# A mixture-of-experts step with the expert loop rebuilt: one weight ring, a swapped gather, split gated outputs

## The diff under test

All expert weights go through one ring of four units of 4 MB (two experts, 16 KB a partition row each), loaded in the order of use. A partition's row now holds 2 neighbouring rows of `w1`, or 4 of `w2`, so one row of 16 KB is contiguous in memory; the normalised tokens and the activated values are permuted to match. A unit is released once, after its last product. The gather has `place` as the stationary operand and the tokens as the moving one, and its result is then transposed. The spread uses a matrix `back` of zeros and ones in float32r; the gate is multiplied into the outputs, which are split in a high and a low part, with one product for each. The biases are stacked as high and low parts for one float32r product. The second product and the spread of a pair run one pair later: within a period TensorE does the whole first product of pair n, with the spread of pair n-2 and the gather of pair n+1 between its parts, and then the second product of pair n-1. VectorE prepares the bias parts before the experts start.

```diff
 
-        w1_ring = sb("w1_ring", [P, 4, 2, 2 * F])
-        w1_ring_at = nc.sbuf_base - 4 * 4 * 2 * 2 * F
-        w2_ring = sb("w2_ring", [P, 4, 2, 2, D])
-        w2_ring_at = nc.sbuf_base - 4 * 4 * 4 * D
+        ring = sb("ring", [P, UNITS, 2, CHUNK])
+        ring_at = nc.sbuf_base - 4 * UNITS * 2 * CHUNK
+        back_half = 2 * 2 * CHUNK
...
-            def load_w1(pair, k, n):
-                if n is not None:
-                    sp.wait_ge(w1_used, n * KD + k - 3)
-                nc.sync.dma_start(w1_ring[:, k % 4], exp_w1[0][bass.ds(pair * 2, 2), k * P:(k + 1) * P, :]
-                                  .rearrange("e p n -> p e n")).then_inc(w1_landed[k % 4], 16)
-
-            def load_w2(pair, s):
+            def load_w1(pair, kk, e, slot):
+                rows = exp_w1[0][bass.ds(pair * 2 + e, 1), kk * 2 * P:(kk + 1) * 2 * P, :]
+                nc.sync.dma_start(ring[:, slot, e, :],
+                                  rows.rearrange("e (p j) n -> p (e j n)", j=2)).then_inc(landed[slot], 16)
+
+            def load_w2(pair, kk, e, slot):
+                rows = exp_w2[0][bass.ds(pair * 2 + e, 1), kk * 4 * P:(kk + 1) * 4 * P, :]
+                nc.sync.dma_start(ring[:, slot, e, :],
+                                  rows.rearrange("e (p j) n -> p (e j n)", j=4)).then_inc(landed[slot], 16)
+
+            def load_period(h, b, pair):
+
+                first = 4 if b else -2
+                for i in range(4):
+                    sp.wait_ge(used, 12 * h + first + i - 3)
+                    for e in range(2):
+                        load_w1(pair, i, e, (first + i) % UNITS)
+                for i in range(2):
+                    sp.wait_ge(used, 12 * h + first + 4 + i - 3)
+                    for e in range(2):
+                        load_w2(pair - 1, i, e, (first + 4 + i) % UNITS)
+
-            def load_w1_half(r, pair, first):
-                n = reg(nc.sync, r * PAIRS + pair, ROUNDS * PAIRS)
-                for k in range(first, first + 4):
-                    load_w1(pair, k, n)
-
-            def load_w2_slots(r, pair, slots):
-                n = reg(nc.sync, r * PAIRS + pair, ROUNDS * PAIRS)
-                for s in slots:
-                    sp.wait_ge(w2_used, n * 4 + s - 3)
-                    load_w2(pair, s)
-
-            def step(r, pair, early=0):
-
-
-                load_w2_slots(r, pair - 1, range(early))
-                load_w1_half(r, pair, 0)
-                load_w2_slots(r, pair - 1, range(early, 4))
-                load_w1_half(r, pair, 4)
-
...
+            def add_b1(h, b):
+
+                pe.wait_ge(picked_b1, 2 * h + b + 1)
+                for c in range(W1N):
+                    own = slice(2 * E * (c % 2), 2 * E * (c % 2 + 1))
+                    mm(psum[:, c, :], pick_b1[own], bias_parts[own, c // 2, :], start=True, stop=False,
+                       skip_group_check=True)
+
+            def add_b2(h, b):
+
+                pe.wait_ge(picked_b2, 2 * h + b)
+                for c in range(YN):
+                    own = slice(2 * E * c, 2 * E * (c + 1))
+                    mm(psum[:, 4 + c, :], pick_b2[own], bias_parts[own, 2, :], start=True, stop=False,
+                       skip_group_check=True)
+
+            def gather(h, b):
+
+                pe.wait_ge(place_ready, 2 * h + b + 1)
+                for c in (1, 0):
+                    if c == 0 and not (isinstance(h, int) and h + b == 0):
+                        pe.wait_ge(back_read, 2 * h + b)
                     for t in range(NTILE):
-                        last = mm(psum[:, 4 + k // 4, (k % 4) * P:(k % 4 + 1) * P],
-                                  x_norm[0:rows[t], t, k * P:(k + 1) * P], place[0:rows[t], t],
+                        last = mm(psum[:, 6 + c, :], place[0:rows[t], t], x_norm[0:rows[t], t, c * BANK:(c + 1) * BANK],
                                   start=(t == 0), stop=(t == NTILE - 1))
-                last.then_inc(done, 1)
-
+            def turn_gathered(h, b):
+
+                for c in range(2):
+                    pe.wait_ge(g_read, 4 * h + 2 * b + 2)
+                    for k in range(4):
+                        at_col = (4 * c + k) * P
+                        last = nc.tensor.transpose(psum[:, 6 + c, k * P:(k + 1) * P],
+                                                   gathered_rows[:, at_col:at_col + P], ident[:])
+                    last.then_inc(gt_ready, 1)
+
...
+            def first_product(h, b, i, j, first=False):
+
+                at_unit = i if first else (4 if b else -2) + i
+                slot = at_unit % UNITS
+                if j == 0:
+                    pe.wait_ge(landed[slot], 96 * h + 32 * (at_unit // UNITS + 1))
+                for c in range(W1N):
+                    for e in range(2):
+                        last = mm(psum[e * SLOTS:(e + 1) * SLOTS, c, :], gathered_t[:, b, 2 * i + j, e, :],
+                                  ring_w1[:, slot, e, j, c * BANK:(c + 1) * BANK],
+                                  start=False, stop=(i == 3 and j == 1), skip_group_check=True)
+                if j == 1:
+                    last.then_inc(used, 1)
+
+            def second_product(h, b, at_unit, i):
+
+                slot = at_unit % UNITS
+                pe.wait_ge(h_t_read, 4 * h + 2 * b + i - 1)
+                pe.wait_ge(landed[slot], 96 * h + 32 * (at_unit // UNITS + 1))
+                for j in range(4):
+                    for c in range(YN):
                         for e in range(2):
-                            last = mm(psum[e * SLOTS:(e + 1) * SLOTS, c, :], gathered_t[:, k, e, :],
-                                      w1_ring[:, k % 4, e, c * BANK:(c + 1) * BANK],
-                                      start=False, stop=(k == KD - 1), skip_group_check=True)
-                    last.then_inc(w1_used, 1)
-
-            def pair_steps(n, final):
-
-
-                pe.wait_ge(gathered_read, 2 * n + 2)
-                first_product(n, range(4, KD))
+                            last = mm(psum[e * SLOTS:(e + 1) * SLOTS, 4 + c, :], h_t[:, 4 * i + j, e, :],
+                                      ring_w2[:, slot, e, j, c * BANK:(c + 1) * BANK],
+                                      start=False, stop=(i == 1 and j == 3), skip_group_check=True)
+                        if i == 1 and j == 3 and c < YN - 1:
+                            last.then_inc(y_ready, 1)
+                last.then_inc(used, 1)
+
+            def spread_tile(h, b, j):
+
+                c, t = divmod(j, NTILE)
+                if j < 2:
+                    pe.wait_ge(h_t_read, 4 * h + 2 * b - 1 + j)
+                    if j == 0:
+                        pe.wait_ge(y_low_ready, 4 * h + 2 * b - 2)
+                        pe.wait_ge(back_read, 2 * h + b - 1)
+                else:
+                    pe.wait_ge(spread_read, 12 * h + 6 * b - 13 + j)
+                z = back[:, b, t * P:t * P + rows[t]]
+                mm(psum[0:rows[t], 6 + j % 2, :], z, y_high[:, c, :], start=True, stop=False)
+                mm(psum[0:rows[t], 6 + j % 2, :], z, y_low[:, c, :], start=False, stop=True).then_inc(spread, 1)
+
+            def period(h, b, first=False, spreads=True, final=False):
+
+
+                if not (first and isinstance(h, int)):
+                    pe.wait_ge(h_ready, 4 * h + 2 * b)
+                add_b1(h, b)
+                pe.wait_ge(gt_read, 4 * h + 2 * b + 2)
+                if not first:
+                    turn_hidden(h, b)
+                for i in range(2):
+                    for j in range(2):
+                        first_product(h, b, i, j, first)
+                        if spreads and 2 * i + j < 3:
+                            spread_tile(h, b, 4 * i + 2 * j)
+                            spread_tile(h, b, 4 * i + 2 * j + 1)
+                if spreads:
+                    pe.wait_ge(spread_read, 12 * h + 6 * b - 6)
+                elif not first:
+                    pe.wait_ge(h_t_read, 4 * h + 2 * b)
+                turn_back(h, b)
+                first_product(h, b, 2, 0, first)
                 if not final:
-
-                    pe.wait_ge(place_ready, n + 2)
-                    pe.wait_ge(y_read, 2 * n + 2)
-                    gather(range(4), gathered)
-                    gather(range(4, KD), gathered)
-                pe.wait_ge(back_read, n + 1)
-                pe.wait_ge(spread_read, 6 * n + 6)
-
-                def transpose_h(half_h):
-
-                    pe.wait_ge(h_ready, 2 * n + half_h + 1)
-                    for k in range(4):
-                        last = nc.tensor.transpose(psum[:, 6 + half_h, k * P:(k + 1) * P],
-                                                   hidden[:, 0, half_h, k * P:(k + 1) * P], ident[:])
-                    last.then_inc(h_t_ready, 1)
-
-                def add_b2():
-
-                    pe.wait_ge(picked_b2, n + 1)
-                    for c in range(YN):
-                        mm(psum[:, 4 + c, :], pick_b2[c * E:(c + 1) * E], b2_rows[c * E:(c + 1) * E, :],
```

(188 more changed lines are left out.)

329 lines of the change are left out of this document (151 added, 178 removed).

## The computation

```python
logits = xt @ router_w + router_b
vals, idx = lax.top_k(logits, TOP_K)                  # 4 of 32
gates = jax.nn.softmax(vals, axis=-1)
combine = jnp.sum(jax.nn.one_hot(idx, N_EXPERTS) * gates[..., None], axis=1)
for e in range(N_EXPERTS):
    gu = xt @ w1[e] + b1[e]                            # w1[e]: 1024 x 2048
    gate = jnp.minimum(gu[:, :D_FF], SWIGLU_LIMIT)
    lin = jnp.clip(gu[:, D_FF:], -SWIGLU_LIMIT, SWIGLU_LIMIT)
    glu = gate * jax.nn.sigmoid(SWIGLU_ALPHA * gate)
    out = (glu * (lin + 1.0)) @ w2[e] + b2[e]          # w2[e]: 1024 x 1024
    acc = acc + combine[:, e:e + 1] * out
```

## The kernel as it stood

| what | value |
|---|---|
| measured time, median of 3 | 1114.95 us (1111.12 to 1115.09) |
| span of the profiled execution | 1110.4 us |
| TensorE matmuls busy | 1078.2 us (97%) |
| VectorE, ScalarE busy | 240.9 us (22%), 158.2 us (14%) |
| read from HBM | 418.74 MB, 378 GB/s over the span |
| share of 16 DMA engines taken by the queue of the loads | 93.1% |
| chain that ended last, by engine | PE 76%, DMA 10%, SyncE's queue 9%, DVE 3% |

### Profiler output for the unedited kernel

One profiled execution on the slowest core, in us unless ns is written; L12 is line 12 of the kernel. 1 busy time (PEld: TensorE's weight loads), 2 busy tenths in 40 slices (PEclk: granted clock), 3 DMA queues, 4 the chain that ended last, 5 costly groups with the idle time before them and its releaser, 6 DMA issues.

```text
span 1110.4 us, 12533 instructions
## 1 busy us (share of the span) xinstructions
PE 1078.2 (97%) x5081; PEld 473.1 (43%) x5081; DVE 240.9 (22%) x434; ACT 158.2 (14%) x263; POOL 78.6 (7%) x69
## 2 busy tenths in 40 slices
PE   8989899999999999999999999999999999999984
PEld 8977444343434343343434343434343343434321
DVE  2682301111203030211111111203030211111113
ACT  5344101110101010101111110101010111111002
POOL 5765100000000000000000000000000000000001
PEclk9999699999999999999999999999999999999998
DMA  9937198999999989899999999999999999999991
GB/s 345 367 138 269 74 351 355 416 420 417 418 419 368 418 351 415 351 413 422 415 420 417 418 419 416 421 413 422 413 422 413 422 415 420 417 418 419 415 412 68
DMA packets 78204, 420.33 MB, mean 379 GB/s; under 512 B 5752, under 2 KB 6296, under 8 KB 45409
## 3 DMA queue, kind: packets, MB, share of 16 engines
q1 hardware_dynamic: 77879, 419.23, 93.1%
q10 hardware_dynamic: 306, 0.84, 0.2%
HBM read 418.74 MB, written 1.49 MB: 378 GB/s over the span
## 4 chain that ended last, share of the span: by engine, by line
PE 76%; DMA 10%; SPq 9%; DVE 3%; ACT 1%; issue 1%; POOL 0%; ACTq 0%; DVEq 0%; POOLq 0%
PE psum L587 33%; PE psum L643 15%; DMA w_ring<-in_exp_w 9%; PE psum L570 9%; PE psum L658 8%; SPq L353 8%; PE psum L488 1%; PE psum L490 1%; PE psum L489 1%; PE psum L547 1%; PE psum L610 1%; PE psum L618 1%; SPq L348 1%; PE psum L577 1%; PE psum L514 1%
## 5 line engine op out<-in xcount | busy, mean ns | idle before, releaser
L587 PE MATMUL psum<-w_ring,work 128*64 128x512 f32 x2048 | 450.0, 597 | 1.5 <-DMA w_ring<-in_exp_w 0.8
L587 PEld LDWEIGHTS psum<-w_ring,work 128*64 128x64 f32 x2048 | 145.0, 138 | 290.5 <-issue 284.9
L643 PE MATMUL psum<-w_ring,work 128*64 128x512 f32 x1024 | 226.3, 598 | 3.3 <-DMA w_ring<-in_exp_w 2.0
L1117 DVE TENSOR_TENSOR x_acc<-x_acc,psum 128x512 f32<-128x512 f32 (+1 forms) x96 | 65.6, 684 | 566.5 <-PE psum L658 566.5
L570 PE MATMUL psum<-place,x_norm 128*128 128x128 f32 (+1 forms) x768 | 137.9, 310 | 0.0
L643 PEld LDWEIGHTS psum<-w_ring,work 128*64 128x64 f32 x1024 | 72.0, 138 | 154.5 <-issue 145.9
L570 PEld LDWEIGHTS psum<-place,x_norm 128*128 128x128 f32 (+1 forms) x768 | 105.4, 189 | 44.3 <-issue 16.0
L658 PE MATMUL psum<-work,back 128*128 128x512 f32 (+1 forms) x192 | 93.6, 614 | 0.0
L835 ACT ACTIVATE work<-psum 128x512 f32<-128x512 f32 x32 | 19.1, 597 | 439.6 <-PE psum L643 439.6
L1179 POOL TENSOR_SCALAR rms<-sumsq 128x3 f32<-128x3 f32 x3 | 0.6, 197 | 983.2 <-ACT x_norm L859 977.7
L1100 DVE TENSOR_SCALAR work<-psum 128x512 f32<-128x512 f32 x32 | 20.6, 686 | 200.7 <-PE psum L587 200.7
(11 more groups left out here) (177 smaller groups left out, 493.8 us busy)
## 6 DMA issues: line engine op xcount, KB each, us to landing
w_ring<-in_exp_w SPq DMA_DIRECT2D x128, 2048.0 KB, 13.9
w_ring<-in_exp_w SPq DMA_DIRECT2D x128, 1024.0 KB, 18.3
w_ring<-in_w_in SPq DMA_DIRECT2D x3, 2048.0 KB, 19.4
w_ring<-in_w_out SPq DMA_DIRECT2D x1, 4096.0 KB, 14.6
w_ring<-in_w_in SPq DMA_DIRECT2D x2, 1024.0 KB, 7.0
x_acc<-in_x_prompt SPq DMA_DIRECT2D x2, 512.0 KB, 3.9
out<-x_norm SPq DMA_DIRECT2D x2, 512.0 KB
gain<-in_norm_ffn_g SPq DMA_DIRECT2D x1, 512.0 KB, 5.9
```

The source lines that it names most:

```text
L587: last = mm(psum[e * SLOTS:(e + 1) * SLOTS, c, :], gathered_t[:, k, e, :], w1_ring[:, k % 4, e, c * BANK:(c + 1) * BANK], start=False, sto ...
L643: last = mm(psum[e * SLOTS:(e + 1) * SLOTS, 4 + c, :], h_t[:, k, e, :], w2_ring[:, s, e, k % 2, c * BANK:(c + 1) * BANK], start=False, sto ...
L1117: V.tensor_tensor(x_acc[0:rows[t], t, c * BANK:(c + 1) * BANK], x_acc[0:rows[t], t, c * BANK:(c + 1) * BANK], psum[0:rows[t], 6 + j % 2, : ...
```

## Forecast, written ahead of the run

The DMA was taken to bound the loop from end to end: restart at 145 us, 895 to 910 us of loads and a 28 us tail give a span of 1068 to 1083; predicted 1077 us, range 1064 to 1094.

## On the chip

Run time went down by 1.2%.

The changed kernel takes 1099.62 us (median of four runs, 1097.26 to 1100.97) against 1113.95 us (1111.12 to 1115.09) for the kernel before: ratio 0.9882, 95% interval 0.9855 to 0.991. The interval lies clear of 1, so the change is clear of the noise, but the gain is 1.2% (14 us), where the forecast had 38 us.

A forecast was written before the change was run, and what follows sets the result against it.

The forecast's parts named there:

- That the DMA bounds the loop, and by how much: Expert loop: rows of 16 KB take about 607 ns, or 431 GB/s, so a pair's loads take 58.3 us.
- That TensorE would get under the DMA's time: Expert loop: a period has about 57 us of TensorE work, under the loads by more than 1 us.
- The gather with its transposes: TensorE in each pair: six float32 matmuls at 0.96 us and about 1 us of transposes make 6.8 us, from 8.44.
- The biases: TensorE in each pair: the bias work stays near 2 us.
- The spread: TensorE in each pair: twelve float32r matmuls at 0.40 us make 4.8 us, from 5.78.
- The restart of the loads: Before the loop: first unit released some 6 us later, at 145 us, behind gather, transposes, copies and 7 us of product.
- A stream bound by the DMA from end to end: Loads after the restart: DMA-bound throughout, 895 us at 431 GB/s or 910 at 424, TensorE one to three units behind.
- The tail: End of the kernel, after the loads: 28 us instead of 26, since the last unit is twice as large.
- The sum: Whole kernel: restart, stream and tail give a span of 1068 to 1083 us, with measured time about 4 us above.
- The counter case: Expert loop: waits for 4 MB units lower TensorE's clock, periods some 62 us, kernel 1135 us; slower had chance 0.03.

## Looking back

### Why the prediction was too low

**In short.** The kernel became faster, as forecast, but 1099.6 us lie outside the forecast range of 1064 to 1094 with its middle at 1077. The gain is 1.2%. Its main cause is the size of the rows in memory: with rows of 16 KB the stream of weights ran at 428 GB/s, and with the new ring, order and TensorE work kept but rows of 8 and 4 KB again it ran at 417, and the kernel took 1119.28 us, 1.0054 (1.0034 to 1.0074) of the kernel before. Of the 37 us by which the stream became shorter, the rows brought some 22 and the rest of the change some 15. The main cause of the miss is the time before the loads restart, which costs the kernel in full: the loads restarted 16.5 us later than before, where the forecast had 6. It had put at nothing the new work on VectorE before the loop, the splitting of the biases, which cost about 7.

**That the DMA bounds the loop, and by how much: right.** The forecast took 160 and 309 ns for rows of 4 and 8 KB, drew a line to 607 ns for 16 KB, and had 431 GB/s. The measured rate was 428 GB/s, or 612 ns for 16 KB. The Trainium skill, "DMA: Bandwidth & Descriptors", section "Where 436 GB/s comes from", puts the ceiling of the 16 ports at 435.2 GB/s; the stretches of 409, 424 and 428 GB/s approach it as the rows grow and agree with it; over single stretches of 10 us the trace shows up to 439, 1% above it. The same section says that for transfers from HBM to SBUF a limit of about 358 GB/s per core binds; here, with one core at work, the loads from HBM ran at 427 to 430 GB/s from 240 to 1060 us, so for this case the measurement decides.

**That TensorE would get under the DMA's time: right, and it was needed; that its sum came out is in part luck.** The forecast had 57 us of work in a period; the chain shows 57.3, and 58.9 in the periods with a stretch at the lower clock, against 58.8 us for the loads. The gather with its transposes was priced well (6.95 us against 6.8). The biases took 1.1 us instead of 2. The spread took 5.2 us against 4.8, but for another reason than forecast: its twelve matmuls cost about 0.23 us each in a row and not 0.40, which is how long one lasts, and the rest is waits, 1.7 us of them for two adds. And the first product, in seven pieces of the chain and no longer in two, took 0.8 us more. With 3.0 us of matmuls added to each period the kernel took 1128.81 us, slower than before, in spite of the long rows. So the long rows gain only where TensorE's period is below the DMA's time. The lighter gather is one way to get there; the same heavier kernel with two adds made earlier got there too, with periods of 58.3 us and 1107.72 us, 0.9943 (0.9922 to 0.9964) of the kernel before. The margin is thin: taken together, TensorE's periods average about 58 us, just under the 58.8 of the loads, and TensorE catches up with the stream only near 850 us, where the chain has its first long piece of waiting for a load.

**The restart of the loads: the step that failed, 10.4 us of the miss.** The forecast said that the first unit is released some 6 us later, since the whole gather, its transposes and copies and 7 us of product come first. What it named measured 7.3 us, from the start of the first gather to the first load. What the forecast left out is the rest of the change before the loop: VectorE splits the biases in 21.5 us, in front of the work that the mixer waits for, and the mixer's result comes 8.3 us later; another 0.8 us went up to the gather, a stretch in which ScalarE's two normalising copies of the tokens, which now write them permuted, take 3.95 us against 2.17. With the splitting moved to where VectorE is idle, the loads restarted some 7 us earlier and the kernel took 1092.02 us, at the upper end of the forecast range; its profiled span fell by 7.4 us.

**A stream bound by the DMA from end to end: missed by 6 us.** The forecast had 895 to 910 us for the stream, 902.5 in the middle. At 428 GB/s the 385.9 MB need 902 us, and they took 908. Behind the first pair's first product there is no second product of an earlier pair for TensorE to do, so it waits 5.6 us for the activation of the first pair and releases the next units late; the stretch from 195 to 205 us moved 247 GB/s.

**The tail: 7 us longer, where the forecast had 2 for a last unit twice as large.** From the last byte to the end the kernel before took 26 us and the changed one 33. The larger last unit is not all of it. TensorE took up the second product of the last pair only at 1061.2 us, behind the spread of the pair before and its adds, and ended it 11.1 us after the last byte instead of 7.2; then 3.4 us instead of 0.5 pass on VectorE between its last add and its next instruction.

```profile
1061.20 13.95 PE L654 MATMUL psum<-ring,work 128*64 128x512 f32 x64
...
1085.19 0.06 DVE L1265 MEMSET most<- 128x1 f32 x1 [3.41 <-issue]
```

What fills these 3.4 us no row shows, and it was not tried.

**The sum.** The middle of the forecast span was 1075.5 us. 10.4 us for the restart, 6 for the holes and 5 for the tail make 1096.9; the span was 1097.1. The forecast time was 1077 us, 2.5 us less than its own terms give (1075.5 and the 4 us between span and measured time). The measured time of the changed kernel stood 2.5 us above its span, not 4.

**The counter case.** The forecast named a fall of TensorE's clock, by waits for the 4 MB units, as the way to a slower kernel. The clock did fall, to half for about 3 us in every second period or so, but behind another wait: 1.7 us for two adds of VectorE. In the changed kernel this did not make the loop slower, for the loads were the bound. Where TensorE was the bound, the wait counted and not the clock: in the kernel with 3.0 us more of matmuls in a period, two adds made earlier took each period from 60.24 to 58.28 us and the kernel from 1128.81 to 1107.72, while the clock had fallen in only one period of twelve there.

### What to carry to other kernels

Where two streams nearly tie, work out both periods after the change: the gain ends at the second one, and here it needed both the longer rows and a period of TensorE below the DMA's. When a kernel streams at the DMA's rate from its first release to its last byte, judge every part of a change by what it does before that release and after that byte; a preparation on an engine that looks 22% busy still costs the whole delay that it causes (here 7 us, from 21.5 us of work) if it stands in front of the work that the start waits for. Before cutting the work of an engine, look at its short waits: two adds in another order took 2.0 us off TensorE's period, where half of a gather is 3.0.

### What was not expected of the hardware

- The rate of the loads by the size of a row, from HBM with one core at work: 409 GB/s at 4 KB, 424 at 8 KB, 428 at 16 KB, with the DMA engines full in all three.
- A wait of TensorE of 1.7 us was followed by a stretch near half the granted clock (0.55 in the mean from 369 to 372 us), but only in some periods: the same wait near 426 us was followed by 1.00, and in the kernel with half of a gather done twice it was followed by a slow stretch once in twelve periods. With that kernel's two adds made earlier, the wait was gone and no period of the loop had such a stretch; once in twelve against none does not show that the wait is the cause.
- The same copy of 128x512 elements on VectorE (L1009) took 0.43 us at 36.98 us, where it began in a gap of GpSimd's subtractions, and 1.41 us at 43.88 and 51.76, beside them. The fifteen operations of the bias splitting, nearly all of them beside GpSimd, came to 21.5 us. Conversely, eight operations of the mixer took 5.85 us after (L1045), where GpSimd was busy for 2.6 of 6 us, and 9.81 us before (L962), where it was busy for 8.5 of 10, and so a part of the delay came back. These are coincidences in time in the traces; no run took GpSimd's work away.
